# Second layer's attention: the product with the values as plain float32 in two halves of the result rows

## The chip, the cores and the metric

One Trainium2 chip, one of its cores. The metric is device time of one launch in microseconds (us); the kernel before took 2569.15 us, the median of three runs (2563.69 to 2571.56). The profiled execution is a run of its own.

## The reference

Two transformer blocks in float32 run one after the other on a sequence of 1024 positions of width 1024. The change lies in the last mixer of the second block, a sliding-window attention: 16 query heads of 64, two key/value heads shared by eight query heads each, blocks of 128 queries that see their own 128 keys and the 128 before them, a bias by distance, and a sink logit for every head. Cut to what matters:

```
def block_fn(args):                                   # for each of 8 blocks of 128 queries
    qn, kn, vn, mn = args                             # kn, vn: 256 keys (previous block and own)
    s = einsum('bqhgd,bkhd->bhgqk', qn, kn) + pos_bias
    s = where(mn, s, NEG_INF)
    m = maximum(max(s, -1), sink)
    p = exp(s - m)
    p = p / (sum(p, -1) + exp(sink - m))
    return einsum('bhgqk,bkhd->bqhgd', p, vn)         # the product with the values
o = lax.map(block_fn, (qb, kb, vb, mask))
return (o * silu(z)) @ w_out
```

## The kernel before, in words

Each engine runs one long list of instructions, written out stage by stage (a function for each stage and engine: `pe_window`, `act_window`, `dve_window`, `pool_window`, `sp_window`). An engine takes its list strictly in order; engines wait for each other by named events (`self.at(...)`, `wait_ge`).

Matrix products are split: an operand is kept as a high part in the rounded type fp32r and a low part, the remainder, also fp32r, and three products high*high, high*low, low*high are added in PSUM (`prods`).

The attention of the second layer (`pe_window` and its four partners) works on 32 items n = (j, m): a pair of heads j (of 8) and two blocks of 128 queries m (of 4). An item is a tile of 128 queries by 4 pieces (two heads, called odd = 0 and 1, times two blocks) of 256 keys. For m = 0 the first block has no previous block, so two of the four pieces are 128 wide. `pipeline` interleaves the stages of several items: in step s an engine does the stages of items s, s-1, s-2 and so on, in the order in which the list names them:

- PE: `score` of item s+1 (12 products of queries with keys), `turned` of s-3 (8 transposes of the shares to PSUM), `values` of s-4 (product of values and turned shares).
- ACT: `turned` of s-3 (copies each turned half from PSUM as the high part `p2h`), `stored` of s-5 (high part `o2h` of the gated result), `exps` of s (four exponentials with sums, and the sink's).
- DVE: `norm` of s-2 (a small reciprocal), `stored` of s-5 (multiplies the product with the gate in place: `zs<-zs,ps`), `top` of s (adds the bias and takes row maxima, four pieces), `turned_low` of s-3 (low part `p2l`: PSUM minus `p2h`).
- POOL: `norm` of s-2 (scales the shares, 128x1024), `sink` of s, `total` of s-1 (two tiny ones on `st`), `stored_low` of s-5 (`o2l`, low part of the gated result).
- SP: `stored_low` of s-5 starts the load of the next gate tile into `zs` once `o2l` is done; `fetch` loads the queries of a head pair, once in four items, right behind such a load.

`stored` and `stored_low` work only for odd items, on the results of two items at once (128x512). There is one buffer `zs`: a load, the multiplication on DVE, the high part on ACT, the low part on POOL, and only then the next load.

The values are prepared in `act_keys`, `dve_keys` and `pool_keys`, in the stage before, beside that stage's large products. They lie as high and low parts in 128-wide strips `vc` (64 columns of values and 64 of zeros, which POOL writes), so that one product 128x128 fills either the upper or the lower 64 result rows of a head pair and adds zeros to the others: for an item and a head, blocks of 256, 128 and 128 columns (for m = 0 two blocks), three products each.

After the 32 items the output projection (`pe_final`, eight inner tiles j for every output tile) starts on PE. ACT, DVE and SP begin their part of it behind the events `WINDOWED`; its inner tile 7 waits for the last `o2l`.

Of the kernel before, what the change touches and what calls it, by code (L numbers as in the profile page):

```python
# [7 lines left out]
F32 = mybir.dt.float32  # L8
FR = mybir.dt.float32r
ALU = mybir.AluOpType  # L10
ACT = mybir.ActivationFunctionType
# [3 lines left out]
NT = 8  # L15
# [129 lines left out]
class Net:  # L145
# [36 lines left out]
    def setup(self):  # L182
# [87 lines left out]
        self.dg2 = m("dg2", 1)  # L270
        self.kx0, self.kx1, self.vt = m("kx0", 28), m("kx1", 29), m("vt", 30)
        self.K2 = [(m(f"k2h{i}", 8 + 2 * i, FR), m(f"k2l{i}", 9 + 2 * i, FR)) for i in range(2)]
        self.vc = m("v2c", 12, FR, cols=4096)
        self.vend = self.sb("v2e", 51, 192, FR, 2048)
        self.nsk = self.sb("nsk", 51, 16, F32, 2816)
        self.T2 = [m(f"t2{i}", 24 + 2 * i, cols=2048) for i in range(2)]
        self.pt2 = [(m(f"p2h{i}", 16 + i, FR), m(f"p2l{i}", 18 + i, FR)) for i in range(2)]
        self.qb = [(m(f"q2h{i}", 20 + i, FR), m(f"q2l{i}", 22 + i, FR)) for i in range(2)]
        otile = [*range(8), *range(28, 36)]
        self.o2h = [m(f"o2h{j}", otile[j], FR) for j in range(8)]  # L280
# [2792 lines left out]
    def act_keys(self, e):  # L3073
# [46 lines left out]
        for j in range(16):  # L3120
            if j in (6, 8):
                self.act_flip(e, "t2%d" % (j // 2 - 3), self.T2[j // 2 - 3])
            if j == 10:
                for i in range(NT):
                    e.wait_ge(*self.at("xs", i))
                for kv in (0, 1):
                    self.act_keys2(e, kv)
            if j == 12:
                e.wait_ge(*self.at("zv2"))
                e.wait_ge(*self.at("prod", "v2t"))  # L3130
                for kv in (0, 1):
                    for hi, of in self.v2_blocks(kv, 0):
                        e.activation(hi, of(self.ps("v2t")), ACT.Copy).then_inc(self.sig["ahi"].up(("v2hi", kv)), 1)
            if j >= 2:
                self.act_w(e, ("b", j))
            if j == 15:
                for n in (0, 1):
                    self.act_exps2(e, n)
            i = self.b_tiles(j)[0][0]
            e.wait_ge(*self.at("prod", ("b", j)))  # L3140
            self.b_tmp_free(e, i)
            if j < 8:
                e.activation(self.tmpr[i % 5][:, :], self.ps(("b", j)), ACT.Copy, scale=0.125).then_inc(
                    self.sig["ahi"].up(("bcopy", j)), 1)
            else:
                e.activation(self.tmp[i % 5][:, :], self.ps(("b", j)), ACT.Silu).then_inc(
                    self.sig["evac"].up(("bcopy", j), ("free", ("b", j))), 1)
# [6 lines left out]
    def dve_keys2(self, e, kv):  # L3154
        e.wait_ge(*self.at("k2hi", kv))
        e.tensor_tensor(self.K2[kv][1][:, :], (self.kx0, self.kx1)[kv][:, :], self.K2[kv][0][:, :].bitcast(F32),
                        ALU.subtract).then_inc(self.sig["vlo"].up(("k2lo", kv)), 1)

    def v2(self, kv, low, blk, odd):

        m = 16 * kv + 8 * low + blk
        if m == 31:
            return self.vend[:, 64 - 64 * odd:192 - 64 * odd]
        return self.vc[:, 128 * m + 64 - 64 * odd:128 * m + 192 - 64 * odd]

    def v2_parts(self, kv):

        rows = lambda p: p.rearrange("p (i c) -> p i c", c=128)
        c, n = 2048 * kv, 7 if kv else 8
        yield rows(self.vc[:, c:c + 128 * n])[:, :, 64:128], None  # L3170
        if kv:
            yield self.vc[:, c + 960:c + 1024], None

    def v2_blocks(self, kv, low):

        c = 2048 * kv + 1024 * low
        n = 7 if kv and low else 8
        rows = lambda p: p.rearrange("p (i c) -> p i c", c=128)
        yield rows(self.vc[:, c:c + 128 * n])[:, :, 64:128], lambda p: rows(p[:, 0:128 * n])[:, :, 64 * kv:64 * kv + 64]
        if n == 7:  # L3180
            yield self.vend[:, 64:128], lambda p: p[:, 896 + 64 * kv:960 + 64 * kv]

    def dve_keys(self, e):
        for event in self.POOL_TMP:
# [39 lines left out]
                self.sig["vlo"].up(("qlow", j), ("free", ("b", j))), 1)  # L3224
        for kv in (0, 1):
            self.dve_keys2(e, kv)
        e.wait_ge(*self.at("prod", "v2t"))
        e.wait_ge(*self.at("v2hi", 1))
        for kv in (0, 1):
            for (l, of), (hi, _) in zip(self.v2_blocks(kv, 1), self.v2_parts(kv)):  # L3230
                ins = e.tensor_tensor(l, of(self.ps("v2t")), hi.bitcast(F32), ALU.subtract)
            ins.then_inc(self.sig["vlo"].up(("v2lo", kv), *([("free", "v2t")] if kv else [])), 1)

    def pool_keys(self, e):
        for event in self.POOL_TMP:
# [14 lines left out]
        for j in range(16):  # L3250
            if j in (6, 8):
                kv = j // 2 - 3
                name = "t2%d" % kv
                T = self.T2[kv][:, :].rearrange("p (h c) -> p h c", h=8)
                e.wait_ge(*self.at("flipped", name, 1))
                e.affine_select(out=T, in_=T, compare_op=ALU.is_ge, fill=NEG, base=128, pattern=[[0, 8], [-1, 256]],
                                channel_multiplier=1).then_inc(self.sig["gps"].up(("banded", kv)), 1)
                e.wait_ge(*self.at("banded", kv))
                e.affine_select(out=T, in_=T, compare_op=ALU.is_gt, fill=NEG, base=0, pattern=[[0, 8], [1, 256]],
                                channel_multiplier=-1).then_inc(self.sig["gps"].up(("t2", kv)), 1)  # L3260
            if j == 10:
                for i in range(NT):
                    e.wait_ge(*self.at("xs", i))
                e.wait_ge(*self.at("gst"))
                e.memset(self.vc[:, :].rearrange("p (i c) -> p i c", c=128)[:, :, 0:64].bitcast(F32), 0.0)
                e.memset(self.vend[:, :].bitcast(F32), 0.0).then_inc(self.sig["gps"].up(("zv2",)), 1)
            if j >= 2:
                self.pool_w(e, ("b", j))

# [31 lines left out]
    def pe_window(self, e):  # L3301
# [21 lines left out]
        def values(n):  # L3323
            j, m = self.ITEMS2[n]
            if m % 2 == 0:
                self.take(e, ("o2", n // 2), ring=self.p_out)
            po, (PH, PL) = self.ps(("o2", n // 2)), self.pt2[n % 2]
            e.wait_ge(*self.at("v2lo", j // 4))
            c = m % 2 * 256
            for odd in (0, 1):  # L3330
                e.wait_ge(*self.at("p2lo", n, odd))
                for blk, c0, c1, p0 in ((2 * m, 0, 256, 128), (2 * m + 1, 128, 256, 384), (2 * m - 1, 0, 128, 0)):
                    if blk < 0:
                        continue
                    V, pc = [self.v2(j // 4, low, blk, odd) for low in (0, 1)], slice(odd * 512 + p0, odd * 512 + p0 + c1 - c0)
                    ins = self.prods(e, po[:, c + c0:c + c1], V, (PH[:, pc], PL[:, pc]),
                                     m % 2 == 0 and odd == 0 and blk == 2 * m, m % 2 == 1 and odd == 1 and blk == 2 * m - 1)
            ins.then_inc(self.sig["prod"].up(("pv2", n)), 1)

        tiles = sorted(self.pool4, key=lambda i: max(x.taken for x in self.halves[2 * i:2 * i + 2]))  # L3340
# [26 lines left out]
    def act_exps2(self, e, n):  # L3367
# [7 lines left out]
        e.wait_ge(*self.at("sink2", n))  # L3375
        e.activation(es, es, ACT.Exp).then_inc(self.sig["evac"].up(("exp2", n)), 1)

    def act_window(self, e):
        def exps(n):
            if n >= 2:  # L3380
                self.act_exps2(e, n)

        def turned(n):
            e.wait_ge(*(self.at("pv2", n - 2) if n >= 2 else self.at(*self.QZ)))
            for odd in (0, 1):
                e.wait_ge(*self.at("prod", ("p2", n, odd)))
                e.activation(self.pt2[n % 2][0][:, odd * 512:odd * 512 + 512], self.ps(("p2", n, odd)), ACT.Copy).then_inc(
                    self.sig["ahi"].up(("p2hi", n, odd)), 1)

        def stored(n):  # L3390
            j, m = self.ITEMS2[n]
            if m % 2:
                e.wait_ge(*self.at(*self.QZ))
                e.wait_ge(*self.at("zmul", n // 2))
                e.activation(self.o2h[j][:, m // 2 * 512:m // 2 * 512 + 512], self.zs[:, :], ACT.Copy).then_inc(
                    self.sig["ahi"].up(("z2hi", n // 2)), 1)

        pipeline(32, [(3, turned), (5, stored), (0, exps)])

    def dve_window(self, e):  # L3400
# [24 lines left out]
            e.wait_ge(*self.at("all2", n))  # L3425
            e.reciprocal(rd, sm).then_inc(vec.up(("share2", n)), 1)

        def turned_low(n):
            PH, PL = self.pt2[n % 2]
            for odd in (0, 1):  # L3430
                c = slice(odd * 512, odd * 512 + 512)
                e.wait_ge(*self.at("p2hi", n, odd))
                e.tensor_tensor(PL[:, c], self.ps(("p2", n, odd)), PH[:, c].bitcast(F32), ALU.subtract).then_inc(
                    self.sig["vlo"].up(("p2lo", n, odd), ("free", ("p2", n, odd))), 1)

        def stored(n):
            if n % 2:
# [2 lines left out]
                e.tensor_tensor(self.zs[:, :], self.zs[:, :], self.ps(("o2", n // 2)), ALU.mult).then_inc(  # L3440
                    vec.up(("zmul", n // 2), ("free", ("o2", n // 2))), 1)

        pipeline(32, [(2, norm), (5, stored), (0, top), (3, turned_low)])

    def pool_window(self, e):
        def norm(n):
# [31 lines left out]

    WINDOWED = (("pv2", 31), ("z2lo", 15), ("z2hi", 15), ("soft2", 31), ("p2lo", 31, 1))

    def pe_final(self, e):
        self.pe_turn_out_wait = None
# [262 lines left out]
```

## Time and profile before

| | us |
|---|---|
| median of three runs | 2569.15 |
| profiled execution | 2563.11 |
| its span (first to last instruction) | 2561.3 |
| second layer's attention, product with the values of item 0 to first product of the output projection | 2340.48 to 2455.87 |
| PE busy in the whole span | 2464.4 (96%) |
| DVE, ACT, POOL busy | 1649.9, 938.5, 623.0 |

PE is TensorE's matmul stream and PEld its weight loads, DVE is VectorE, ACT ScalarE, POOL GpSimd, SP the queue that issues DMAs. Times in a timeline count from the first instruction. A bracket at the end of a row, as [0.44 <-PE ps L67], says how long the engine was idle before the instruction and which instruction ended that. L67 and the like are the lines of one-line helpers, so instructions are told apart by their tiles: `p2h,v2c` is the product with the values here, `pt,vf` the one of the first layer's attention, `k2h,q2h` a score, `ident,tmp` a transpose.

### The profile page before, as it was taken

Reading aid. Unit: us, or ns where it says so; the run is one execution under the profiler, and the core shown is the slowest. Engines: PE = TensorE matmul, PEld = TensorE weight load, DVE = VectorE, ACT = ScalarE, POOL = GpSimd, SP = SyncE. Lnnn points to the kernel's source line nnn. Section 1 sums busy time; section 2 is a strip of 40 time slices with the busy share of each in tenths; the row PEclk is TensorE's granted clock in tenths of the full one; section 3 lists DMA queues with packets and bytes.
Section 4 is the critical chain, followed back from the end, with each engine's and each line's share of the span. In section 5 each row is a group of like instructions: output and inputs, shape, how many; then the busy total and the mean of one; then the engine's idle time right before and its main releaser. Section 6 shows DMA issues by size and latency. Waiting matters only on the chain.

```text
span 2561.3 us, 32217 instructions
## 1 busy us (share of the span) xinstructions
PE 2464.4 (96%) x12320; PEld 2022.9 (79%) x12320; DVE 1649.9 (64%) x2768; ACT 938.5 (37%) x1837; POOL 623.0 (24%) x516
## 2 busy tenths in 40 slices
PE   7899999998998999999999999999999999999998
PEld 5688888766886788888888877888877787788987
DVE  4599999366426898887744359476586566105833
ACT  5521221466124333333312234233334146226842
POOL 3157422354453000000000220000000036234753
PEclk9999999999999999999999999999999999999999
DMA  5112333102354365664623132322346224442252
GB/s 190 34 42 66 96 93 92 57 2 83 123 185 127 113 212 178 186 197 127 238 76 113 62 111 77 104 82 99 115 154 239 69 74 148 158 143 90 97 165 99
DMA packets 264324, 302.10 MB, mean 118 GB/s; under 512 B 11273, under 2 KB 216557, under 8 KB 264173
## 3 DMA queue, kind: packets, MB, share of 16 engines
q1 hardware_dynamic: 263860, 299.96, 36.1%
q8 instruction: 99, 1.62, 0.3%
q14 instruction: 53, 0.43, 0.0%
q10 hardware_dynamic: 312, 0.09, 0.0%
HBM read 228.15 MB, written 70.29 MB: 117 GB/s over the span
## 4 chain that ended last, share of the span: by engine, by line
PE 65%; DVE 6%; ACT 1%; DMA 1%; issue 1%; POOL 1%; SPq 0%; DVEq 0%; ACTq 0%
PE ps L67 63%; PE ps L70 2%; DVE tmp L76 1%; DVE pwa L76 1%; DVE wl L76 1%; DVE tmp L79 0%; DMA raw<-in_w_ffn_gate 0%; DVE B2l L76 0%; DMA raw<-in_a_w_out 0%; ACT wh L73 0%; DVE pwb L76 0%; DVE X L79 0%; ACT tmp L73 0%; DVE ws L76 0%; DVE XO L79 0%
## 5 line engine op out<-in xcount | busy, mean ns | idle before, releaser
L76 POOL TENSOR_TENSOR wl<-raw,wh 128x512 fp32r<-128x512 f32 (+1 forms) x224 | 294.5, 1336 | 1557.5 <-ACT wh L73 1557.5
L73 ACT ACTIVATE wh<-raw 128x512 fp32r<-128x512 f32 (+1 forms) x388 | 226.4, 621 | 238.1 <-PE ps L67 178.2
L67 PE MATMUL ps<-B2h,wh 128*128 128x512 f32 x616 | 243.2, 395 | 10.6 <-DVE tmp L76 9.4
L67 PE MATMUL ps<-B2h,wl 128*128 128x512 f32 x616 | 240.7, 391 | 0.0
L67 PE MATMUL ps<-B2l,wh 128*128 128x512 f32 x616 | 240.6, 391 | 0.0
L73 ACT ACTIVATE tmp<-ps 128x512 f32<-128x512 f32 (+5 forms) x161 | 117.2, 738 | 295.5 <-PE ps L67 280.3
L73 ACT ACTIVATE wh<-ws 128x512 fp32r<-128x512 f32 x152 | 94.4, 626 | 292.2 <-DVE ws L76 264.7
L67 PE MATMUL ps<-ah,wh 128*128 128x512 f32 (+1 forms) x608 | 192.4, 394 | 8.6 <-DVE al L76 4.4
L76 DVE TENSOR_TENSOR tmp<-tmp,ps 128x512 f32<-128x512 f32 x204 | 138.7, 685 | 87.1 <-PE ps L67 68.7
L67 PE MATMUL ps<-B3h,wh 128*128 128x512 f32 x448 | 178.3, 398 | 15.5 <-DVE B3l L76 7.3
L67 PE MATMUL ps<-al,wh 128*128 128x512 f32 (+1 forms) x608 | 190.5, 390 | 0.0
L67 PE MATMUL ps<-ah,wl 128*128 128x512 f32 (+1 forms) x608 | 190.4, 390 | 0.0
L67 PE MATMUL ps<-B3h,wl 128*128 128x512 f32 x448 | 176.1, 393 | 0.0
L67 PE MATMUL ps<-B3l,wh 128*128 128x512 f32 x448 | 176.0, 393 | 0.0
L100 DVE MATCH_REPLACE8 sm<-m,sm 128x384 f32<-128x384 f32 (+2 forms) x192 | 168.7, 896 | 0.0
L97 DVE MAX8 m<-sm 128x8 f32<-128x384 f32 (+2 forms) x192 | 163.0, 900 | 0.0
L67 PEld LDWEIGHTS ps<-B2h,wh 128*128 128x128 f32 x616 | 116.2, 189 | 36.0 <-DVE tmp L76 10.7
L76 DVE TENSOR_TENSOR X<-X,ps 128x1024 f32<-128x1024 f32 (+1 forms) x56 | 59.6, 1068 | 131.3 <-PE ps L67 131.3
L67 PEld LDWEIGHTS ps<-ah,wh 128*128 128x128 f32 (+1 forms) x608 | 113.3, 187 | 35.8 <-issue 10.1
L67 PEld LDWEIGHTS ps<-B2h,wl 128*128 128x128 f32 x616 | 116.2, 189 | 24.6
L67 PEld LDWEIGHTS ps<-B2l,wh 128*128 128x128 f32 x616 | 116.3, 189 | 23.9 <-issue 0.2
L67 PEld LDWEIGHTS ps<-ah,wl 128*128 128x128 f32 (+1 forms) x608 | 113.6, 187 | 24.8 <-issue 0.2
(296 smaller groups left out, 5575.5 us busy)
## 6 DMA issues: line engine op xcount, KB each, us to landing
ada<-in_ada_w SPq DMA_DIRECT2D x48, 512.0 KB, 3.6
raw<-in_w_in SPq DMA_DIRECT2D x37, 512.0 KB, 4.5
raw<-in_a_w_in SPq DMA_DIRECT2D x33, 512.0 KB, 4.7
gates<-tmp SPq DMA_DIRECT2D x32, 512.0 KB, 3.0
raw<-in_w_ffn_gate SPq DMA_DIRECT2D x24, 512.0 KB, 5.1
hd<-tmp SPq DMA_DIRECT2D x22, 512.0 KB, 4.1
gf<-hd SPq DMA_DIRECT2D x22, 512.0 KB, 7.0
raw<-in_a_w_out SPq DMA_DIRECT2D x20, 512.0 KB, 3.4
```

The lines of the kernel that those rows point to most:

```text
L67: return self.e.matmul(*a, **k) if self.e else Ins()
L70: return self.e.transpose(*a, **k) if self.e else Ins()
L73: return self.e.activation(*a, **k) if self.e else Ins()
L76: return self.e.tensor_tensor(*a, **k) if self.e else Ins()
L97: return self.e.max(*a, **k) if self.e else Ins()
L100: return self.e.match_replace(*a, **k) if self.e else Ins()
```

## The change

The product with the values is done in plain float32, in two halves of the result rows: for each block of keys the 64-column values are the stationary operand of two products, one with the turned shares of head 0 into result rows 0 to 63, one with those of head 1 into rows 64 to 127. The high and low parts of the shares, the zero strips and the split of the values go. Each turned half is copied from PSUM once, by ACT for head 0 of even items, by DVE otherwise, into four buffers instead of two pairs. The values are copied once, by ACT. The first layer's attention has its product in this form already (`pe_attend`, `turned1`).

```
-        self.vc = m("v2c", 12, FR, cols=4096)
-        self.vend = self.sb("v2e", 51, 192, FR, 2048)
+        self.V2 = m("v2f", 12)
-        self.pt2 = [(m(f"p2h{i}", 16 + i, FR), m(f"p2l{i}", 18 + i, FR)) for i in range(2)]
+        self.PT2 = [m(f"ptw{i}", 16 + i) for i in range(4)]
 act_keys, j == 12
-                e.wait_ge(*self.at("zv2"))
                 e.wait_ge(*self.at("prod", "v2t"))
-                for kv in (0, 1):
-                    for hi, of in self.v2_blocks(kv, 0):
-                        e.activation(hi, of(self.ps("v2t")), ACT.Copy).then_inc(self.sig["ahi"].up(("v2hi", kv)), 1)
+                e.activation(self.V2[:, :].rearrange("p (k i c) -> p k i c", k=2, c=64),
+                             self.ps("v2t")[:, :].rearrange("p (i k c) -> p k i c", k=2, c=64), ACT.Copy).then_inc(
+                    self.sig["evac"].up(("v2",), ("free", "v2t")), 1)
 dve_keys: the low parts of the values go; pool_keys, j == 10: the memsets of zeros go
 pe_window, values
-            po, (PH, PL) = self.ps(("o2", n // 2)), self.pt2[n % 2]
-            e.wait_ge(*self.at("v2lo", j // 4))
+            po, P = self.ps(("o2", n // 2)), self.PT2[n % 4]
+            e.wait_ge(*self.at("v2"))
...
+            for blk, c0, c1, p0 in ((2 * m, 0, 256, 128), (2 * m + 1, 128, 256, 384), (2 * m - 1, 0, 128, 0)):
+                if blk < 0:
+                    continue
+                for odd, r in ((0, slice(0, 64)), (1, slice(64, 128))):
+                    e.wait_ge(*self.at("p2t", n, odd))
+                    k = odd * 512 + p0
+                    ins = e.matmul(po[r, c + c0:c + c1], self.V2[:, v + blk * 64:v + blk * 64 + 64], P[:, k:k + c1 - c0],
+                                   start=m % 2 == 0 and blk == 2 * m, stop=m % 2 == 1 and blk == 2 * m - 1)
+    def turned2(self, e, n, odd, signal):
+        c = slice(odd * 512, odd * 512 + 512)
+        e.wait_ge(*(self.at("pv2", n - 4) if n >= 4 else self.at(*self.QZ)))
+        e.wait_ge(*self.at("prod", ("p2", n, odd)))
+        to, src = self.PT2[n % 4][:, c], self.ps(("p2", n, odd))
+        ins = e.tensor_copy(to, src) if signal is self.sig["vec"] else e.activation(to, src, ACT.Copy)
+        ins.then_inc(signal.up(("p2t", n, odd), ("free", ("p2", n, odd))), 1)
 act_window, turned
+            if n % 2 == 0:
+                self.turned2(e, n, 0, self.sig["evac"])
 dve_window, turned (in the place of turned_low)
+            if n % 2:
+                self.turned2(e, n, 0, vec)
+            self.turned2(e, n, 1, vec)
-    WINDOWED = (("pv2", 31), ("z2lo", 15), ("z2hi", 15), ("soft2", 31), ("p2lo", 31, 1))
+    WINDOWED = (("pv2", 31), ("z2lo", 15), ("z2hi", 15), ("soft2", 31))
```

## Rows read from the trace of the kernel before

**Rows 1.** Windows: us, busy us of each engine (count), granted clock, DMA share, GB/s.
```profile
2250.00:2320.00 70.00, 70.00 (x319) 57.82 (x320) 3.71 (x5) 15.66 (x23) 18.16 (x15) 1.00 0.41 124
2340.00:2460.00 120.00, 118.81 (x1102) 112.15 (x1101) 95.31 (x327) 97.74 (x331) 85.60 (x103) 0.99 0.25 82
```

**Rows 2.** Chain that ended last, 2330 to 2465: start, us, what.
```profile
2375.08 2.91 PE ps L67 x26
...
2448.36 2.59 DMA zs<-qd
```

**Rows 3.** Timeline of PE, one full item: start, us, form, count.
```profile
2374.83 0.36 PE L67 MATMUL ps<-p2h,v2c 128*128 128x256 f32 x1
...
2377.01 0.39 PE L67 MATMUL ps<-k2h,q2h 64*128 64x256 f32 x2
...
2377.91 1.09 PE L70 MATMUL ps<-ident,tmp 128*128 128x128 f32 x8
...
2378.76 0.36 PE L67 MATMUL ps<-p2h,v2c 128*128 128x256 f32 x1
```

**Rows 4.** Timeline of PE, first layer's attention.
```profile
540.93 0.66 PE L67 MATMUL ps<-pt,vf 128*64 128x128 f32 x8
541.52 0.66 PE L70 MATMUL ps<-ident,tmp 128*128 128x128 f32 x4
```

**Rows 5.** Timeline of DVE, second layer's attention.
```profile
2370.00 0.69 DVE L76 TENSOR_TENSOR zs<-zs,ps 128x512 f32<-128x512 f32 x1 [0.44 <-PE ps L67]
...
2377.28 0.69 DVE L76 TENSOR_TENSOR zs<-zs,ps 128x512 f32<-128x512 f32 x1 [0.45 <-DMA zs<-qd]
```

**Rows 6.** Timeline of POOL, the same stretch.
```profile
2372.12 0.20 POOL L76 TENSOR_TENSOR st<-st,sk 128x4 f32<-128x4 f32 x1 [0.59 <-DVE st L103]
2372.27 0.20 POOL L76 TENSOR_TENSOR st<-st 128x4 f32<-128x4 f32 x1
2373.16 1.29 POOL L76 TENSOR_TENSOR o2l<-zs,o2h 128x512 fp32r<-128x512 f32 x1 [0.69 <-ACT o2h L73]
...
2376.26 0.20 POOL L76 TENSOR_TENSOR st<-st,sk 128x4 f32<-128x4 f32 x1
...
2379.66 0.20 POOL L76 TENSOR_TENSOR st<-st,sk 128x4 f32<-128x4 f32 x1 [0.86 <-DVE st L103]
```

**Rows 7.** Timeline of ACT, the same stretch.
```profile
2371.48 1.09 ACT L73 ACTIVATE p2h<-ps 128x512 fp32r<-128x512 f32 x2 [0.80 <-PE ps L70]
```

**Rows 8.** Loads of zs: nine from 2351 to 2412, then six to 2455.
```profile
DMA to landing us min/median/max: 2.6/3.0/3.3
...
DMA to landing us min/median/max: 2.6/2.7/2.8
```

**Rows 9.** Groups of DVE, first layer's attention: count | busy us, mean ns | idle.
```profile
L85 DVE COPY pt<-ps 128x512 f32<-128x512 f32 x12 | 8.3, 689 | 4.1 <-PE ps L70 3.9
```

**Rows 10.** Timelines of PE and DVE, start of the attention.
```profile
2340.48 0.56 PE L67 MATMUL ps<-p2h,v2c 128*128 128x256 f32 x1
...
2343.01 0.38 PE L67 MATMUL ps<-k2h,q2h 64*128 64x256 f32 x2
...
2347.12 0.69 DVE L76 TENSOR_TENSOR zs<-zs,ps 128x512 f32<-128x512 f32 x1 [0.44 <-PE ps L67]
```

**Rows 11.** Timelines of DVE, POOL and PE, end of the attention.
```profile
2456.76 0.69 DVE L76 TENSOR_TENSOR zs<-zs,ps 128x512 f32<-128x512 f32 x1 [3.85 <-DMA zs<-qd]
...
2458.19 1.28 POOL L76 TENSOR_TENSOR o2l<-zs,o2h 128x512 fp32r<-128x512 f32 x1 [4.23 <-ACT o2h L73]
...
2460.69 0.39 PE L67 MATMUL ps<-o2h,wh 128*128 128x512 f32 x1
```

**Rows 12.** Windows, as rows 1: first layer's attention, start of the second's.
```profile
510.00:530.00 20.00, 17.91 (x182) 12.14 (x184) 11.78 (x55) 12.42 (x40) 13.55 (x17) 1.00 0.00 1
...
2339.30:2342.70 3.40, 3.40 (x19) 3.40 (x17) 3.21 (x14) 2.99 (x12) 2.55 (x4) 0.50 0.01 2
```

**Rows 13.** Timeline of PE, the wait ahead of that drop of the clock.
```profile
2338.15 0.39 PE L67 MATMUL ps<-k2h,q2h 64*128 64x256 f32 x2 [2.03 <-DVE st L103]
```

More of the change, by code:

```diff
@@ L3157, in dve_keys2 @@
                         ALU.subtract).then_inc(self.sig["vlo"].up(("k2lo", kv)), 1)
[L3159 to L3181, printed above, removed]
     def dve_keys(self, e):
@@ L3226, in dve_keys @@
             self.dve_keys2(e, kv)
[L3227 to L3232, printed above, removed]
     def pool_keys(self, e):
@@ L3260, in pool_keys @@
                                 channel_multiplier=-1).then_inc(self.sig["gps"].up(("t2", kv)), 1)
[L3261 to L3266, printed above, removed]
             if j >= 2:
@@ L3326, in values @@
                 self.take(e, ("o2", n // 2), ring=self.p_out)
-            po, (PH, PL) = self.ps(("o2", n // 2)), self.pt2[n % 2]
-            e.wait_ge(*self.at("v2lo", j // 4))
[L3329 to L3337, printed above, removed]
+            po, P = self.ps(("o2", n // 2)), self.PT2[n % 4]
+            e.wait_ge(*self.at("v2"))
+            c, v = m % 2 * 256, j // 4 * 512
+            for blk, c0, c1, p0 in ((2 * m, 0, 256, 128), (2 * m + 1, 128, 256, 384), (2 * m - 1, 0, 128, 0)):
[6 more added lines that the diff above has]
+                                   start=m % 2 == 0 and blk == 2 * m, stop=m % 2 == 1 and blk == 2 * m - 1)
             ins.then_inc(self.sig["prod"].up(("pv2", n)), 1)
@@ L3383, in turned @@
         def turned(n):
[L3384 to L3388, printed above, removed]
+            if n % 2 == 0:
+                self.turned2(e, n, 0, self.sig["evac"])
         def stored(n):
@@ L3426, in norm, with turned @@
             e.reciprocal(rd, sm).then_inc(vec.up(("share2", n)), 1)
[L3428 to L3434, printed above, removed]
+        def turned(n):
+            if n % 2:
+                self.turned2(e, n, 0, vec)
+            self.turned2(e, n, 1, vec)
         def stored(n):
@@ L3441, in stored @@
                     vec.up(("zmul", n // 2), ("free", ("o2", n // 2))), 1)
-        pipeline(32, [(2, norm), (5, stored), (0, top), (3, turned_low)])
+        pipeline(32, [(2, norm), (5, stored), (0, top), (3, turned)])
     def pool_window(self, e):
```

## The prediction

> **What bounds the kernel now.** First the windows [rows 1]: in the second layer's attention PE is busy for 118.8 of 120 us. DVE has 95.3, ACT 97.7, POOL 85.6. In the stage before, PE is busy for 70.00 of 70 us. Then the chain that ended last [rows 2]: for 100 us of the stretch its pieces are PE's alone (2.91 us of scores and product, 1.02 us of transposes, item after item), and only at the end does it run over a load of `zs`. So PE sets the period. In PE's timeline [rows 3] a full item runs from 2374.83 to 2378.76, 3.93 us: the product takes 2.18, the scores 0.90, the transposes 0.85. Of four items one has m = 0; its chain piece is shorter by 0.68, so four take 3 x 3.93 + 3.25 = 15.04.
>
> Before any gain is counted the next limit has to be found. One is near: the multiplication at 2370.00 waited for PE, that at 2377.28 for the load, each about 0.45 us [rows 5]. So the loop of the single buffer `zs` would run hardly faster than PE does now, and a saving of 1.15 us an item on PE meets it.
>
> **The product on PE.** Removed: 18 products an item (2.18 us). Added: 6. What one costs in the new form the first layer shows [rows 4]: eight records of 128 columns, two for each product, in two halves of the rows, take 541.52 - 540.93 = 0.59 us. These are two products for each half; beside two changes of form (about 0.05 ahead and 0.10 behind) 0.44 is left, 0.22 for a block of 128 columns, both halves. A block of 256 columns is not in the trace. It costs no less than one of 128 (0.22) and, if nothing overlaps, four times that (0.88). I take twice, 0.44, since the streamed columns double. An item has 256 + 128 + 128: 0.44 + 0.22 + 0.22 + 0.15 = 1.03; for m = 0 0.81. The change of form also falls on the transposes before (0.10, in the 0.15). PE's item becomes 0.90 + 0.85 + 1.03 = 2.78, four items 10.9 instead of 15.04. By that alone the stretch would shrink by 33 us.
>
> A rule speaks against even this. By the Trainium skill (FP8 and Floating Point Precision, TensorE Precision Notes) true FP32 takes four passes through the array; two halves of 512 columns would then be 4096 columns an item, at 2.4 GHz an estimate of 1.71 us beside the 2.18 of now, and PE would stay the bound. The first layer's rows give 0.88 for the same columns, so the passes of the two halves run side by side there.
>
> **The zs loop, which I take as the new bound.** I follow it from one start of `zs<-zs,ps` (call it Z) to the next. `top` of the item is behind it on DVE; `sink` on POOL starts when `top` is done, at Z + 2.38 for a full item (2377.28 to 2379.66), Z + 2.12 for m = 0 (2370.00 to 2372.12) [rows 5, 6]. `total` follows after 0.15 and the next instruction can start after 0.15 more, so `o2l` can start at Z + 2.68 or 2.42. In the trace it starts at Z + 3.16, 0.69 us late, because ACT's `o2h` is late, and ACT is late because it copied two turned halves first, which had waited 0.80 for PE [rows 6, 7]. In the changed order ACT has no copy at all in the steps with `stored` (s even, so s-3 odd): `o2h` starts once the multiplication is done. `o2l` takes 1.29, the issue 0.03, the load 2.7 (six loads [rows 8]); with queries loading behind it 3.0 to 3.3, I take 3.15; DVE starts 0.03 after landing. Sums:
> - full item, queries behind (5 times): 2.68 + 1.29 + 0.03 + 3.15 + 0.03 = 7.18
> - full item, none behind (2): 6.73
> - m = 0 (6): 2.42 + 1.29 + 0.03 + 2.7 + 0.03 = 6.47
> - the two last, without `top`: POOL still has a `norm` (1.9) and a `total` in front in one, 6.2; nothing in the other, 5.5.
>
> Fifteen intervals: 35.9 + 13.5 + 38.8 + 11.7 = 99.9. Now they take 2347.12 to 2456.76, 109.6 [rows 10, 11]. Gain 9.7.
>
> Does another engine need longer? POOL from `o2l` on: Z + 2.68, the next `sink` 3.10 later (2373.16 to 2376.26 [rows 6]), then `total`, done 0.35 after that, 0.1 to DVE's `norm` and next multiplication: about Z + 6.3 for a full item, below 6.73 and 7.18; for m = 0 6.0, below 6.47. DVE: four copies of now at 0.60 from start to start become three of 689 ns busy in the first layer [rows 9], also about 0.60; with two `top`, two `norm` and the multiplication about 6.0 in two items. PE: 5.6 in two. All three fit, POOL with 0.2 to 0.4 to spare. An instruction that now waits in a new place is DVE's copy (for PE's transposes instead of ACT's `p2h`); behind it stands the next item's `top`. The transposes of s-3 follow a `norm` that POOL finished a step earlier, so I cost this at nothing; without that cover it is bounded by the 0.85 of the transposes an item.
>
> **Start and end.** PE runs alone ahead of the first multiplication. The products of items 0 and 1 stand in that chain: 2.53 us (2340.48 to 2343.01, at half the clock [rows 10, 12]) against about 1.5, and 2.18 against 1.03: 2.2 saved, of which I count 1.8, as a score moves into the slow time. At the end the output projection's inner tile 7 starts at 2460.69; the last `o2l` ends at 2459.47 [rows 11]. PE is early after the change and waits for it, so this 1.2 us goes too, to about 1.1.
>
> **Prepared values.** The memsets on POOL, two copies on ACT and three on DVE become one copy. They lie beside a PE that is busy for all of 70 us [rows 1]: nothing gained; bounds 0 and the few us of one late copy.
>
> **Sum.** 1.8 + 9.7 + 1.1 = 12.6, less 0.3 for one drop of the clock in the thinner end (half of the 3.4 us of such a drop [rows 12] at most, if PE has no slack): 12.3. Against the profiled execution, 2563.11, that is 2550.8. The median of the runs stands 6.0 higher, so for the median of the changed kernel I expect 2569.15 - 12.3 = 2556.9, rounded 2557.
>
> **Rivals.**
> 1. The loop does not get shorter, since ACT stays late in it (copies of even items wait for PE and push `exps` and `o2h`). For: ACT does wait for PE now [rows 7]. Against: in the steps that hold `stored` it has no copy. Then `o2l` starts at Z + 3.16 as now, the intervals are 7.66, 7.2 and 7.2, and with start and end some 5 us are gained: 2564.
> 2. The halves run one after the other, or 256 columns cost 0.88: product 1.9, PE 3.65 an item, bound still PE; four items 0.8 to 1.1 shorter, 8 times: 2560 to 2564. Against: rows 4.
> 3. The loop never waits for the load and POOL binds at 6.0 to 6.3: 16 us, 2553.
> 4. Slower: PE's granted clock falls. Place: the gaps that the change opens while PE waits for `top` to free a score's PSUM, about 0.7 to 1.4 us once in two items. Price: at the lower level, 1.2 GHz, two items cost 11.2 instead of 5.6. With a share f of the time at it they cost 5.6/(1 - f/2); that passes the 7.52 of now at f = 0.51. At f = 0.6 it is 8.0, so 16 x 0.5 = 8 us slower, 2577; with f = 1 2628. For: a wait of 2.03 us [rows 13] stands ahead of the drop to 0.50 at 2339.3 [rows 12]. Against: from 510 to 530 PE was busy for 17.9 of 20 us, 90%, at granted clock 1.00 [rows 12]; here I expect about 85 to 90% in the same counting.
> The Trainium skill (TensorE: Matmul & The Clock Gate, What's actually happening) says the throttled state is the default and activity releases it; by that rule thinner work is a risk, and the stretch 510 to 530 shows that it did not decide at 90%.
>
> **How the numbers follow.** Forecast 0.67, rival 1 0.11, rival 2 0.06, rival 3 0.07, rival 4 0.09. Medians of such runs scatter by some 4 us (2563.69 to 2571.56), so the likeliest case alone has 2551 to 2563. From rival 3 to rivals 1 and 2 with that scatter: 2548 to 2567; outside lies most of rival 4. A measurement of this kernel can tell about 0.3%, 7.7 us, from no change: the forecast and rival 3 are faster by more, rivals 1 and 2 mostly not. Faster 0.74, within 0.17, slower 0.09.
>
> **What would show it.** Multiplications `zs<-zs,ps` 7.2 and 6.5 us apart in turn, each waiting for DMA and none for PE; `o2h` right after the multiplication and `o2l` right after `total`, with no wait for ACT; the product 1.0 us an item, 0.44 for its block of 256 columns; PE idle 0.7 to 1.4 us before a score in every second item, at clock 1.00. Wrong it is if the multiplications wait for PE (rival 2), if `o2l` waits for ACT (rival 1), or if granted 0.50 fills the stretch (rival 4).

## The result, and the profile after

The changed kernel takes 2555.77 us, the median of five runs (2554.03 to 2557.78); five runs of the kernel before beside them took 2571.56 (2563.69 to 2573.83). The ratio is 0.9945, with a 95% interval of 0.9931 to 0.9958. The forecast was 2557.0. The profiled execution took 2555.2 us, its span is 2553.4.

The two spans differ by only 7.9 us, less than the medians do (15.8). Most of the rest is the clock in a part of the program that the change doesn't touch. Here is the start of the first layer's attention, first in the kernel before, then in the one after (us, busy us and counts of PE, PEld, DVE, ACT, POOL, granted clock, DMA share, GB/s):

```profile
510.00:524.00 14.00, 12.68 (x126) 8.51 (x127) 8.07 (x39) 8.67 (x29) 10.06 (x13) 1.00 0.01 2
```
```profile
510.00:524.00 14.00, 13.60 (x86) 8.51 (x87) 5.57 (x27) 6.89 (x23) 7.31 (x9) 0.54 0.00 1
```

In the profiled execution of before the granted clock was here at its lower level only from 499.5 to 509.8; after, from 498.9 to 522.8. The same product starts at 456.51 before and 456.77 after, ahead of this stretch, and at 569.74 and 574.11 behind it: 4.1 us later by it. Smaller shifts in other stages ahead of the change, one of 2.0 us around a drop of the clock at 860.8 that only the profile of after has, make it 5.76 us by the score of item 5. In the profiles of the eight experiments this stretch of half clock lasts over 20 us, up to 37.5; the profile of before caught a short one (2563.11, when 17 further runs of that kernel have a median of 2570.54). So the change is read from one place to the end: from the score of item 5, the first product behind the last common wait, to the end of the span. Before that is 2561.31 - 2338.15 = 223.16 [rows 13], after 2553.40 - 2343.91 = 209.49. **The change is worth 13.7 us there; 12.3 was forecast.** The rows of after for this score and for the first and the last multiplication (before: [rows 10, 11]):

```profile
2343.91 0.39 PE L67 MATMUL ps<-k2h,q2h 64*128 64x256 f32 x2 [2.04 <-DVE st L103]
```
```profile
2351.30 0.69 DVE L76 TENSOR_TENSOR zs<-zs,ps 128x512 f32<-128x512 f32 x1 [0.32 <-PE ps L67]
...
2449.76 0.69 DVE L76 TENSOR_TENSOR zs<-zs,ps 128x512 f32<-128x512 f32 x1 [3.55 <-DMA zs<-qd]
```

The gain comes in three parts:

| part (Z is a multiplication `zs<-zs,ps`) | before | after | gain | forecast |
|---|---|---|---|---|
| score of item 5 to first Z | 8.97 | 7.39 | 1.6 | 1.8 |
| first Z to last Z | 109.64 | 98.46 | 11.2 | 9.7 |
| last Z to the end | 104.55 | 103.64 | 0.9 | 1.1, less 0.3 |

**PE no longer sets the period.** Windows of the kernel after, in the same columns, against [rows 1]:

```profile
2340.00:2460.00 120.00, 104.81 (x997) 80.83 (x995) 91.03 (x333) 84.68 (x309) 92.19 (x112) 0.99 0.32 113
2350.00:2440.00 90.00, 78.86 (x822) 60.61 (x822) 77.88 (x290) 72.35 (x271) 74.92 (x92) 1.00 0.28 98
```

PE has 104.8 of 120 us where it had 118.8, and gaps at full clock. In its timeline (start, us, form, count, wait in brackets; against [rows 3]) the product of a full item is one row of twelve records, and 1.02 us lie between its start and the next score, where it had 2.18:

```profile
2375.82 1.09 PE L67 MATMUL ps<-ptw,v2f 128*64 128x256 f32 x12
2376.84 0.39 PE L67 MATMUL ps<-k2h,q2h 64*128 64x256 f32 x2
...
2380.61 0.33 PE L67 MATMUL ps<-k2h,q2h 64*128 64x128 f32 x2 [0.57 <-DVE st L103]
```

The last row is a gap: PE waits 0.57 us for DVE's row maxima to free the score's PSUM.

**The chain now runs round the gate buffer.** One turn of it from the chain of waits (start, us, what), against [rows 2], where the chain was PE's:

```profile
2378.21 0.69 DVE zs L76
2378.89 0.40 DVE tmp L103
...
2380.59 0.35 POOL st L76 x2
2380.93 1.25 POOL o2l L76
...
2382.20 3.29 DMA zs<-qd
...
2385.51 0.69 DVE zs L76
```

It reads as the prediction's sum: the multiplication and four row maxima on DVE (2.38 us to `sink`), two tiny operations and `o2l` on POOL, the load, the next multiplication. The rows of the three engines, against [rows 5], [rows 7] and [rows 6]:

```profile
2378.21 0.69 DVE L76 TENSOR_TENSOR zs<-zs,ps 128x512 f32<-128x512 f32 x1 [0.42 <-DMA zs<-qd]
...
2385.51 0.69 DVE L76 TENSOR_TENSOR zs<-zs,ps 128x512 f32<-128x512 f32 x1 [0.96 <-DMA zs<-qd]
```
```profile
2378.93 0.63 ACT L73 ACTIVATE o2h<-zs 128x512 fp32r<-128x512 f32 x1 [0.77 <-DVE zs L76]
```
```profile
2380.59 0.20 POOL L76 TENSOR_TENSOR st<-st,sk 128x4 f32<-128x4 f32 x1 [0.83 <-DVE st L103]
...
2380.89 1.28 POOL L76 TENSOR_TENSOR o2l<-zs,o2h 128x512 fp32r<-128x512 f32 x1
```

`o2h` starts as soon as the multiplication is done, and `o2l` at Z + 2.68, with no wait of its own; before it was Z + 3.16 behind ACT [rows 6]. The waits between 2350 and 2440 say the same (who waited for whom: us in total, times, longest), first before, then after:

```profile
POOL o2l L76 <- ACT o2h L73: 6.6, 12, 0.7
DVE zs L76 <- PE ps L67: 2.9, 7, 0.4
DVE zs L76 <- DMA zs<-qd: 2.1, 5, 0.4
```
```profile
DVE zs L76 <- DMA zs<-qd: 6.7, 13, 1.0
PE ps L67 <- DVE st L103: 6.3, 11, 0.6
...
DVE zs L76 <- PE ps L67: 0.3, 1, 0.3
```

Seven multiplications waited for PE and five for the load; now thirteen wait for the load and one for PE. At the end, against [rows 11], PE reaches inner tile 7 early and waits for the last `o2l`:

```profile
2452.62 0.47 PE L67 MATMUL ps<-o2h,wh 128*128 128x512 f32 x1 [0.29 <-POOL o2l L76]
```

### The profile page after: what moved, and what is told of

It is laid out like the page before. It is cut to its first block, busy times and chain, and to the rows that moved or that the text cites. A ratio compares the mean times of both kernels' runs of the same rounds, so it can differ in the third digit from the quotient of the medians.

```text
span 2553.4 us, 31756 instructions
## 1 busy us (share of the span) xinstructions
PE 2442.4 (96%) x12144; PEld 1982.7 (78%) x12144; DVE 1638.7 (64%) x2749; ACT 917.2 (36%) x1788; POOL 619.7 (24%) x514
## 4 chain that ended last, share of the span: by engine, by line
PE 61%; DVE 8%; DMA 2%; POOL 1%; ACT 1%; issue 1%; SPq 0%; DVEq 0%; ACTq 0%
PE ps L67 60%; DMA zs<-qd 2%; DVE tmp L76 1%; DVE tmp L103 1%; POOL o2l L76 1%; PE ps L70 1%; DVE pwa L76 1%; DVE tmp L79 1%; DVE wl L76 1%; ACT wh L73 0%; DVE X L79 0%; DVE B2l L76 0%; DVE zs L76 0%; DVE pwb L76 0%; DVE XO L79 0%
```

## The experiments

Theory A is the prediction's: after the change the single gate buffer's loop sets the period, POOL's round stands just below it, and PE has slack. The rivals: PE, or ACT or DVE with their copies, still sets it. Each experiment ran beside the kernel before (17 runs of it with a median of 2570.54 beside two_gates, before_two_gates, low_first and copies_on_act; 8 with 2570.70 beside the others). As the half clock around 510 differs by some us from profile to profile, the stretch from item 5's score to the end and the time from first to last multiplication stand beside the ratios; they come from one profile each.

| kernel | median (runs) | ratio, 95% | first to last Z | score of item 5 to end |
|---|---|---|---|---|
| before | 2571.56 (5) | 1 | 109.64 | 223.16 |
| after | 2555.77 (5) | 0.9931 to 0.9958 | 98.46 | 209.49 |
| two_gates | 2549.16 (4) | 0.9905 to 0.9930 | 88.52 | 201.28 |
| before_two_gates | 2570.03 (12) | 0.9984 to 1.0001 | 108.37 | 222.47 |
| low_first | 2550.48 (5) | 0.9906 to 0.9930 | 92.26 | 203.33 |
| copies_on_act | 2558.89 (6) | 0.9942 to 0.9968 | 102.95 | 215.61 |
| halves_apart | 2559.08 (5) | 0.9932 to 0.9966 | 99.69 | 211.20 |
| more_product | 2560.65 (4) | 0.9942 to 0.9975 | 100.76 | 212.69 |
| copies_on_dve | 2559.43 (4) | 0.9941 to 0.9971 | 99.80 | 210.82 |
| two_gates_low_first | 2544.71 (4) | 0.9888 to 0.9922 | 89.70 | 202.45 |

### Two gate buffers after the change: two_gates

```diff
+        self.ZS = [self.zs[:, :], self.tmp[4][:, 0:512]]
...
-        e.wait_ge(*(self.at("z2lo", m - 1) if m else self.at("prod", "v2")))
+        e.wait_ge(*(self.at("z2lo", m - 2) if m > 1 else self.at("t3free", 19) if m else self.at("prod", "v2")))
...
-            if n % 2 and n < 31:
-                self.sp_z2(e, n // 2 + 1)
+            if n % 2 and n < 29:
+                self.sp_z2(e, n // 2 + 2)
...
```

The lines left out use the two buffers in turn in the load, the multiplication, the high part and the low part, and start the second load ahead of the pipeline. The second buffer is half of a tile `tmp`, and rows name it so.

> The changed kernel with two buffers for the gate tile instead of one, so that a load no longer waits for the low part of the tile before. Theory (the loop over the single buffer is the new bound): the multiplications no longer wait for a load; POOL's round binds next, 6.26 us for an interval with a full item and 5.98 with m = 0 instead of 6.4 to 7.3, and the two last intervals shrink from 5.5 to 4 or 5. First to last multiplication 98.5 to about 89 us, some 9 us less than the changed kernel. Rival (another engine binds already, the load's wait only fills its slack): under 3 us.

The loop is gone: first to last Z takes 88.52 instead of 98.46, in intervals of 6.26 and 5.98 in turn (but for one of 6.58 and the last two, 4.34 and 4.23). No multiplication waits for a load any more. POOL's timeline shows what binds at 6.26:

```profile
2381.52 1.28 POOL L76 TENSOR_TENSOR o2l<-zs,o2h 128x512 fp32r<-128x512 f32 x1
2382.75 1.90 POOL L76 TENSOR_TENSOR tmp<-tmp,st 128x1024 f32<-128x1024 f32 x1
2384.61 0.20 POOL L76 TENSOR_TENSOR st<-st,sk 128x4 f32<-128x4 f32 x1
...
2385.25 1.89 POOL L76 TENSOR_TENSOR tmp<-tmp,st 128x1024 f32<-128x1024 f32 x1 [0.29 <-DVE st L88]
2387.54 0.20 POOL L76 TENSOR_TENSOR st<-st,sk 128x4 f32<-128x4 f32 x1 [0.40 <-DVE st L103]
...
2387.84 1.29 POOL L76 TENSOR_TENSOR o2l<-tmp,o2h 128x512 fp32r<-128x512 f32 x1
```

Two long scalings, `o2l`, four tiny ones and two short hand-overs from DVE fill the round from one `o2l` to the next, 6.32 us here. The chain of waits, added up by line from 2340 to 2450, has no load of the gate left (`qd<-tmp` is a store at its start, 2342.23):

```profile
by line: POOL tmp L76 32.2%; PE ps L67 16.7%; POOL o2l L76 14.6%; DVE tmp L103 12.8%; POOL st L76 7.4%; DVE zs L76 4.3%; PE ps L70 4.2%; DMA qd<-tmp 2.6%; issue 2.2%; DVE st L88 1.2%; ACT tmp L73 0.9%; DVE tmp L76 0.6%; DVE st L103 0.4%; DV
```

This is the round that the prediction gave as 6.3 and 6.0. So theory A holds with both its limits. Of the 9.9 us, 8.2 reach the end of the stretch: the time from the last Z to the end grew by 1.7, since PE's products ahead of it are now what comes last there.

### The same edit in the kernel before: before_two_gates

> The kernel before with the same two buffers. Theory (before the change PE set the period, 15.04 us for four items): nothing of the period goes; 0 to 2 us at the end, where PE waited for the last low part. Rival (the loop over the single buffer was a bound before too): 6 to 9 us less, as in the changed kernel.

Nothing that can be told from none (0.9984 to 1.0001); the stretch is 0.7 us shorter, nearly all of it in the last intervals, within the 0 to 2 expected. PE is busy for all of 90 us, and the chain is PE's:

```profile
2350.00:2440.00 90.00, 90.00 (x877) 85.06 (x876) 77.43 (x277) 79.34 (x277) 67.33 (x82) 1.00 0.27 92
```
```profile
by line: PE ps L67 66.2%; PE ps L70 25.2%; ACT tmp L73 3.4%; DMA qd<-tmp 2.6%; ACT p2h L73 2.3%; DVE tmp L103 1.5%; ACT o2h L73 0.5%; issue 0.4%; ACT st L73 0.2%; DVE st L103 0.0%; ACTq L63 0.0%
```

The buffer that is worth 8 us after the change was worth 0.7 before it. The pair shows that the change moved the bound from PE to the loop.

### `o2l` ahead of `sink` and `total` on POOL: low_first

```diff
-        pipeline(32, [(2, norm), (0, sink), (1, total), (5, stored_low)])
+        pipeline(32, [(2, norm), (5, stored_low), (0, sink), (1, total)])
```

> The changed kernel with POOL's low part of the gated result ahead of its sink and total of the same step. Theory (the loop is the bound and 2.1 to 2.4 us of it are the wait for the row maxima, which the low part doesn't need): the low part starts about 2.1 us after the multiplication instead of 2.4 to 2.7, intervals 6.1 to 6.7, limited by POOL's round of 6.0 to 6.3: 4 to 5 us less than the changed kernel. Rival (POOL's order only moves the wait: the sink comes later, so exponentials and total do too): no change within 1.5 us, or slower.

`o2l` starts at Z + 2.01 instead of 2.68, with one line moved; two rows of DVE and POOL, and the waits from 2350 to 2440:

```profile
2377.46 0.67 DVE L76 TENSOR_TENSOR zs<-zs,ps 128x512 f32<-128x512 f32 x1
```
```profile
2377.62 1.90 POOL L76 TENSOR_TENSOR tmp<-tmp,st 128x1024 f32<-128x1024 f32 x1 [0.29 <-DVE st L88]
2379.47 1.29 POOL L76 TENSOR_TENSOR o2l<-zs,o2h 128x512 fp32r<-128x512 f32 x1
```
```profile
POOL tmp L76 <- DVE st L88: 10.1, 29, 1.3
...
DVE zs L76 <- DMA zs<-qd: 2.1, 2, 1.8
```

The start of `o2l` is now set by the `norm` in front of it; between 2350 and 2440 the load is in time but twice, and the intervals fall to about 6.2, POOL's round again. The saving from first to last Z is 6.2 us, where 4 to 5 were expected. So the 2.4 us of row maxima that stood inside the loop were a choice of order on POOL.

### Both edits: two_gates_low_first

> The changed kernel with two gate buffers and POOL's low part ahead of its sink. Theory (with the loop gone POOL's own round binds; with the low part first both of its steps have the uncovered hand-over from total over DVE's reciprocal to the next scaling, 2 x 1.85 + 4 x 0.15 + 1.25 + 2 x 0.34 = 6.2 us): no better than two gate buffers alone, 0 to 2 us more. Rival (the gains of the two add up): another 4 to 6 us less than either.

First to last Z takes 89.70, in intervals of 6.23, and the stretch 202.45: no better than two_gates. Two ways round one limit give no more than one. Its median is the lowest of all, but that does not come from this stretch, which is 1.2 us longer than with two_gates; the stages before differ, mostly by the half clock around 510 (23.9 us in its profile, 30.7 in that of two_gates). Which of the two is faster these runs don't settle. Both beat the kernel before and the one after.

### All four copies on ACT: copies_on_act

```diff
-            if n % 2 == 0:
-                self.turned2(e, n, 0, self.sig["evac"])
+            for odd in (0, 1):
+                self.turned2(e, n, odd, self.sig["evac"])
...
-            if n % 2:
-                self.turned2(e, n, 0, vec)
-            self.turned2(e, n, 1, vec)
+            return
```

> The changed kernel with all four copies of two items on ACT, as the high parts were before. Theory 1 (the prediction's reason: ACT was late because it copied ahead of the high part of the gated result): the low part on POOL waits for ACT again by 0.3 to 0.7 us in each interval, 4 to 8 us more. Theory 2 (ACT was late because its copies waited for a PE that was behind; PE is ahead now): the copies end in time, under 1.5 us more.

This tests the prediction's reason why ACT was late before. With every copy on ACT again, `o2l` should have waited for ACT as often as before, 6.6 us in 12 waits. The waits from 2350 to 2440:

```profile
DVE zs L76 <- DMA zs<-qd: 6.2, 11, 1.4
...
ACT ptw L73 <- PE ps L70: 3.7, 7, 1.4
...
POOL o2l L76 <- ACT o2h L73: 0.8, 2, 0.4
```

It waited for 0.8 us, twice. So the copies by themselves do not make ACT late; with PE ahead ACT can do all four. Before, its copies waited far more for PE:

```profile
ACT p2h L73 <- PE ps L70: 10.6, 18, 0.8
```

That ACT was late because PE brought their input late fits both kernels, but no run changes that alone. The price of Theory 2, under 1.5 us, was not met: the median is 3.1 us above after, and the stretch is 6.1 us longer. The clock has part in this: its profile alone has drops behind the first multiplication.

```profile
2365.70:2369.10 3.40, 3.40 (x22) 2.85 (x23) 1.77 (x9) 1.72 (x8) 3.40 (x5) 0.50 0.23 67
2444.20:2451.10 6.90, 6.41 (x35) 4.26 (x34) 1.15 (x3) 3.12 (x8) 5.05 (x4) 0.51 0.11 38
2461.30:2464.70 3.40, 3.40 (x10) 2.63 (x9) 0.19 (x1) 0.68 (x2) 2.52 (x2) 0.50 0.85 295
```

13.7 us at half clock cost up to half of that. Away from the drops the copies cost the loop nothing: nine intervals between them take 60.68 us (2383.92 to 2444.60), the same nine after 60.62 (2378.21 to 2438.83). The 6.1 us lie in the first four intervals, in the last two and behind them. The first interval, 0.9 us longer, is ahead of these drops. Whether the copies brought the drops about, one profile can't tell.

### All four copies on DVE: copies_on_dve

```diff
-            if n % 2 == 0:
-                self.turned2(e, n, 0, self.sig["evac"])
+            return
...
-            if n % 2:
-                self.turned2(e, n, 0, vec)
-            self.turned2(e, n, 1, vec)
+            for odd in (0, 1):
+                self.turned2(e, n, odd, vec)
```

> The changed kernel with all four copies of two items on DVE. Theory (the loop is the bound; DVE has about 5.8 us of work in two items and comes to 6.4): within 2 us of the changed kernel. Rival (the copies on DVE stand ahead of the row maxima and are on the path): 0.3 us an item or more, 5 to 10 us more.

The stretch is 1.3 us longer than after, within the 2 us expected. The multiplications wait for the load as before (12 between 2350 and 2440) and `o2l` for nothing: the loop is the bound, and the load with queries behind it was slow four times here instead of three. Where the copies are done decides little as long as the loop is longer than DVE's and ACT's work.

### The two halves one after the other: halves_apart

```diff
-            for blk, c0, c1, p0 in ((2 * m, 0, 256, 128), (2 * m + 1, 128, 256, 384), (2 * m - 1, 0, 128, 0)):
...
-                for odd, r in ((0, slice(0, 64)), (1, slice(64, 128))):
+            for odd, r in ((0, slice(0, 64)), (1, slice(64, 128))):
+                for blk, c0, c1, p0 in ((2 * m, 0, 256, 128), (2 * m + 1, 128, 256, 384), (2 * m - 1, 0, 128, 0)):
...
```

> The changed kernel with the product's loops exchanged: all blocks of head 0 first, then all of head 1, so that products for the lower and the upper result rows no longer alternate. Theory (the two halves run side by side on PE only since they alternate): an item's product takes 1.73 + 0.15 = 1.9 us instead of 1.03, two items on PE 7.3 us, above the loop's 6.4 to 7.3: first to last multiplication 98.5 to about 107 us, 8 to 10 us more. Rival (plain float32 is as fast by itself in this shape, or PE overlaps them in any order): product about 1.0 us still, no change.

This expectation missed: first to last Z grew by 1.2 us and the stretch by 1.7. PE's timeline shows why:

```profile
2384.16 1.57 PE L67 MATMUL ps<-ptw,v2f 128*64 128x256 f32 x12
2385.66 0.38 PE L67 MATMUL ps<-k2h,q2h 64*128 64x256 f32 x2
```

The product of a full item takes 1.50 us (2384.16 to 2385.66), not the expected 1.9, so products of the two halves still run beside each other in part, although none alternates with another. And 0.48 more an item fits into PE's gaps.

The start of this product also shows what one half costs alone. In the first 0.54 us from just ahead of it PE starts two records, both of head 0 by the program's order; in the kernel after, with the halves in turn, it starts four in the same time, two for each head (rows of the product's tiles alone: us, busy us and count of PE, PEld, DVE, ACT, clock, DMA share, GB/s; this kernel, then after):

```profile
2384.10:2384.64 0.54, 0.48 (x2) 0.33 (x3) 0.00 (x0) 0.33 (x1) 1.00 0.00 0
```
```profile
2375.76:2376.30 0.54, 0.48 (x4) 0.34 (x6) 0.00 (x0) 0.33 (x1) 1.00 0.00 0
```

So a half takes as long alone as beside the other, and the rival, that plain float32 is as fast by itself, is out: in turn the two halves run side by side. The other part of the theory, that they do so only when they alternate, is what failed.

### More product on PE: more_product

```diff
-            for blk, c0, c1, p0 in ((2 * m, 0, 256, 128), (2 * m + 1, 128, 256, 384), (2 * m - 1, 0, 128, 0)):
+            for blk, c0, c1, p0 in ((2 * m, 0, 256, 128), *[(2 * m + 1, 128, 256, 384)] * 3, (2 * m - 1, 0, 128, 0)):
```

> The changed kernel with the product of the second block (128 columns) done three times instead of once, so that its share in the result is tripled: 0.44 us more on PE an item, 6.5 instead of 5.6 us in two items. Theory (the gate loop is the bound at 6.56 us on average for two items and PE has some 0.9 to spare): 0 to 3 us more. Rival (PE's product is still on the path): 0.44 x 32 = 14 us more.

The product with the second block is done three times, so its share counts threefold in the result. A full item's product then takes 1.45 us (2380.15 to the score at 2381.60):

```profile
2380.15 1.52 PE L67 MATMUL ps<-ptw,v2f 128*64 128x256 f32 x20
2381.60 0.39 PE L67 MATMUL ps<-k2h,q2h 64*128 64x256 f32 x2
```

0.43 us an item by 32 items is 14 us of PE; the stretch grew by 3.2, just above the 0 to 3 expected, and the multiplications still wait for the load (15 of 16). PE has slack, so what the change saved on it beyond the loop's length was worth nothing: 13.7 us came of the 33 by which its items are shorter.

## Why the prediction was right

**The product.** 1.03 was forecast and 1.02 measured. The block of 256 columns, which no row of before showed, was put at 0.44 between 0.22 and 0.88; with 0.22 for each block of 128 and 0.15 for the changes of form 0.43 is left for it. Rival 2 is out. The estimate by the Trainium skill (FP8 and Floating Point Precision, TensorE Precision Notes), 1.71 for all columns in four passes one after the other, is above what was measured even with the halves apart, 1.50: it leaves out that the two halves run side by side.

**The next limit.** This decided the forecast: a saving of 33 us by PE's items alone was cut to some 10 by a loop that could be followed row by row in the trace of before. The fifteen intervals:

| interval | forecast | after |
|---|---|---|
| full item, queries behind the load (5) | 7.18 | 7.32, 7.30, 7.32 and 6.64, 6.68 |
| full item, none behind (2) | 6.73 | 6.63, 6.89 |
| m = 0 (6) | 6.47 | 6.39 to 6.52 |
| last but one, last | 6.2, 5.5 | 5.49, 5.44 |
| sum | 99.9 | 98.46 |

Two terms were mis-sized, each by about 0.7 us in the sum. The load with queries behind it was taken as slow in all five cases, at 3.15. It was slow in three, at 3.29, and took 2.62 to 2.66 in the other two, though the queries' two loads are issued 0.4 and 0.8 us after its start each time; [rows 8] had shown only a few such loads. The term was near other kernels' times: in more_product all five took 3.08 to 3.31. In the chain, a slow one and the next, with none behind:

```profile
2382.20 3.29 DMA zs<-qd
...
2389.23 2.65 DMA zs<-qd
```

And the last interval but one was given a `norm` that POOL would have in front of `o2l`. In fact POOL had begun it 0.47 us before the multiplication came at 2438.83, so it ran beside the multiplication and `o2h`:

```profile
2438.36 1.89 POOL L76 TENSOR_TENSOR tmp<-tmp,st 128x1024 f32<-128x1024 f32 x1 [0.29 <-DVE st L88]
...
2440.36 1.27 POOL L76 TENSOR_TENSOR o2l<-zs,o2h 128x512 fp32r<-128x512 f32 x1
```

`o2l` starts at Z + 1.53; with nothing in front, in the last interval, it is Z + 1.42. (The 6.2 of the forecast means about Z + 2.15.) Both errors go the same way, and the gain of the loop was 11.2 rather than 9.7.

**ACT.** The result was right (`o2h` follows at once, rival 1 is out), the reason given for it only half: "no copy in the steps with `stored`" is not needed for it, as copies_on_act showed.

**POOL just below.** 6.3 and 6.0 against 6.26 and 5.98 once the loop was out of the way. Rival 3 describes the two_gates kernel, not this one, and its price doesn't follow from its condition: 7 x 6.3 + 6 x 6.0 + 11.7 for the last two is 91.8, 17.8 us less than 109.6, and with start and end some 20 us are gained, not 16. So its time was 2549 rather than 2553, and the lower bound of 2548 left it no room for scatter. In two_gates the stretch gained 21.9.

**The clock.** In the stretch it stayed at 1.00 with PE busy for 88%, as the first layer had led one to expect [rows 12]. PE's waits of 0.57 us (0.7 to 1.4 had been forecast, and in every second item) did not bring it down. The one drop ahead of the first multiplication is there as before, 0.50 for some 3.4 us; the 0.3 set aside for a drop at the end was not needed. Rival 4 did not come, though copies_on_act shows that such drops can come in this stretch.

**Start, end, prepared values.** 1.6 for 1.8, and 0.9 for 1.1. In the stage before, PE is busy for 70.00 of 70 us, as it was [rows 1], so the copies and memsets that went there gave nothing.

**The sum** of the stretch is 13.7 for 12.3. That the median came within 1.1 us of the forecast (2555.77 for 2556.9) is in part luck: by the medians the gain is 15.8, but the five runs of before stood 2.4 us above the 2569.15 from which the forecast was worked out. What was not foreseen is that the profiled execution of before was one with a short half clock in the first layer, so that the two spans taken alone would have said 7.9.

## What to carry to other kernels

Before a saving on the bounding engine is counted, follow every loop through a single buffer from one use to the next with the trace's own rows, and take the longest; here it held back more than half of what PE saved, and could be forecast to 1.5 us in 100. Once the loop is the bound, look at what stands inside it for no reason of data: one line in POOL's order was worth 6 us, a second buffer 8, and the same buffer had been worth 0.7 before. Compare two profiles from a common point on, as the clock in another stage can hide part of a difference in the span; here one stretch hid 4.1 of 13.7 us.

## What the runs showed of the hardware

- A plain float32 product into one half of the result rows took as long alone as two did side by side, one in each half: in 0.54 us two records started in halves_apart and four in the kernel after, at clock 1.00. Issued one half after the other, the halves still overlapped in part: 1.50 us for a full item, against 1.02 in turn.
- In the kernel after, of five 256 KB loads behind each of which two 512 KB loads were issued on the same queue, 0.4 and 0.8 us after its start, three took 3.29 us and two 2.62 to 2.66. They alternated there, but not in other kernels (all five 3.08 to 3.31 in more_product). The loads with none behind took 2.64 to 2.87. Why is open; it was not tried.
- The half clock at the start of the first layer's attention lasted from 10.2 to 37.5 us in ten profiles of kernels that are the same up to there.
